# The front of a hybrid state-space and attention layer: small loads on ScalarE's queue, V's raw weights in a buffer of their own, block 2 squared earlier, and K rotated from a swapped copy

## The chip, the cores and the metric

The kernel runs on all 8 cores of one Trainium2 chip, one launch, each core with its own instruction streams for TensorE (PE), VectorE (DVE), ScalarE (ACT), GpSimd (POOL) and SyncE (SP, which here only issues DMAs). The cores exchange nothing: each computes keys, values and the far part of the scan for all tokens, and queries and output for its own 256 tokens. The time is the device time in microseconds (us) of the slowest core.

## What is computed

```
h   = rms_norm(x, norm_g) * (1 + scale) + shift       # scale, shift, gate from silu(c) @ ada_w + ada_b
p   = h @ w_in                                        # columns: K, V, xBC, dt, Q, gates
k   = axial_rope(rms_norm(k_heads, k_norm_g))         # 4 K/V heads of 64; 2048 latent tokens
q   = axial_rope(rms_norm(q_heads, q_norm_g))         # 16 heads, own tokens
o   = softmax(q k^T / 8) v                            # over 2048 latent and 256 context keys
y   = bidirectional chunked SSD scan of conv(xBC), dt # 16 heads, chunks of 128
out = rms_norm(x + gate * (concat(o * silu(g), rms_norm(y * silu(z))) @ w_out), final_g)
# axial_rope: per head 2 halves, each of two quarters of 16: (x1 cos - x2 sin, x2 cos + x1 sin)
```

The context tokens (256) get K without rotation; their entries of the rotation table are 1 and 0, so the same code serves them.

## The kernel before

There are four stages (front, columns, attention, output), with a barrier behind the front. The change touches only `stage_front`. It holds x transposed in SBUF, channels on partitions (8 slices `k` of 128 channels), tokens in five blocks: block 0 of 256 context tokens, blocks 1 to 4 of 512 tokens; in tiles of 128 tokens these are tiles 0-1, 2-5, 6-9, 10-13, 14-17.

The order of work is written by hand for each engine, with semaphores between them; each engine runs its list in order.

- **SyncE** loads, in this order: identity and seven lists of small vectors (`rows`), block 0 of x, the first of four 2 MB chunks of `ada_w`, block 1, the other chunks, K's raw weights (1 MB, `w_raw`), block 2; then waits until K's weights are split (`wk_split`), because V's raw weights come into the same buffer; V's weights, the step columns `dt_w`, bias, gains, rotation tables, blocks 3 and 4.
- **Norm of a block.** ScalarE squares the slices (`squares`, L474). For blocks 0 and 1 TensorE sums each slice over channels with a matrix of ones (L328). For blocks 2 to 4 GpSimd adds the eight squared slices first (`add_over_channels`, L629) and TensorE does one product (`add_whole`, L337). ScalarE takes the root (`token_rms`, L484), VectorE the reciprocal (`token_rstd`, L675), GpSimd multiplies six slices by it (L610), VectorE two (L681).
- **Modulation.** TensorE multiplies silu(c) with the four chunks (L348) and turns the rows (L356); VectorE forms shift and scale. Then ScalarE applies them (`modulate`, L506), makes the high part `h_hi` (L520), and VectorE the low part `h_lo` (`split_h`, L690): every product is done as three products of high and low parts.
- **Per tile n.** TensorE: K products into `acc` (L387 to L389), V products into `fr_v_acc`, then it turns tile n-2 (`turn_tile`, L408). ScalarE: `take(n)`: square of K (L549), copy of K to `raw` (L553), copy of V (L560); `head_rms(n-1)` (L566); `high(n-3)` (L576); a part of the next block's modulation; for some tiles four squares of the block after it. VectorE: `total(n)` (L728), `rotate(n-1)` (L735 to L760), `low(n-3)` (L769), a part of `split_h`, and after the last tile of a block the reciprocal of the block after next. TensorE's K products of tile n wait for `k_taken` of tile n-2, ScalarE's copy waits for `rot_done` of tile n-2, TensorE's turn of tile n-2 waits for `rot_done` of it.

`rotate` before, VectorE: reciprocal of the heads' rms, K times that, times the cosine table into `r1`, the two swapped quarters times the sine table into `r2`, sum.

Names in the profile leave numbers out: `fr_r` is `r1` or `r2`, `staging` is the buffer that holds the chunks and K's raw weights and later the squares of the late blocks, `first_w` holds the squares of blocks 0 and 1.

## Time and profile before

| | |
|---|---|
| median of 3 runs | 955.28 us (955.04 to 959.55) |
| profiled execution, its own time | 959.56 us |
| its span, core 3 (slowest) | 957.7 us |
| spans of cores 0 to 7 | 939.2, 941.5, 954.6, 957.7, 952.5, 956.6, 944.0, 949.4 |
| mean granted TensorE clock, same order | 0.938, 0.941, 0.910, 0.913, 0.908, 0.916, 0.930, 0.929 |
| busy, core 3: PE, DVE, ACT, POOL | 851.6, 665.0, 384.2, 420.1 us |
| the front ends, columns begin | at about 220 us |

The profile is of one execution, and the rows below are of its slowest core, core 3, where nothing else is said. The granted clock is a share of full speed. A row of the timeline gives the start, the time of one or several merged instructions (xcount), and in brackets the idle time ahead of it and what ended it.

### The profile page before, as it was taken

What the parts mean: (1) busy time and instruction counts of PE and PEld (TensorE: products, weight loads), DVE (VectorE), ACT (ScalarE), POOL (GpSimd) and SP (SyncE); (2) the same over time, 40 slices, a digit from 0 to 9 for tenths busy, and PEclk for the clock granted to TensorE, in tenths of its full rate; (3) what the DMA queues carried; (4) which work ended last, traced back from release to release, by engine and by line L of the source; (5) the groups of instructions that cost most, each with busy time, mean ns of one, the idle gap of its engine ahead of it and who ended that gap; (6) DMA issues with size and microseconds to landing.
All of it is one profiled execution on the core that took longest, in us unless ns stands there. A gap on an engine that the chain in (4) does not pass through costs nothing. (4 is left out here: it accounts for less than half of the span.)

```text
span 957.7 us, 12209 instructions; the slowest of 8 cores (939.2 to 957.7 us)
## 1 busy us (share of the span) xinstructions
PE 851.6 (89%) x4585; PEld 641.2 (67%) x4585; DVE 665.0 (69%) x850; ACT 384.2 (40%) x662; POOL 420.1 (44%) x290
## 2 busy tenths in 40 slices
PE   4787888998999999999998779996899999999596
PEld 1267787996888888888788778975344433444385
DVE  1267999762776678666886788576766666876773
ACT  2365764424432233233332534441344343355431
POOL 0416784001144535245455744323155544568350
PEclk9979899999999999999999998875688998999798
DMA  7974112552213230223214795483333435000201
GB/s 216 312 225 151 51 45 83 159 146 55 70 36 78 72 81 30 72 72 84 62 45 101 197 271 138 113 205 121 86 109 74 131 99 138 12 12 7 88 1 44
DMA packets 110373, 97.88 MB, mean 102 GB/s; under 512 B 8649, under 2 KB 95721, under 8 KB 109291
## 3 DMA queue, kind: packets, MB, share of 16 engines
q1 hardware_dynamic: 103563, 91.34, 34.9%
q10 hardware_dynamic: 6752, 5.77, 1.9%
q8 instruction: 36, 0.59, 0.3%
q14 instruction: 22, 0.18, 0.1%
HBM read 82.11 MB, written 14.98 MB: 101 GB/s over the span
## 5 line engine op out<-in xcount | busy, mean ns | idle before, releaser
L1828 DVE SCALAR_TENSOR_TENSOR cm_y<-cm_cells,cols,cm_y 128x1036 f32<-128x1036 f32 (+1 forms) x80 | 147.1, 1839 | 2.8
L2547 ACT ACTIVATE at_prob<-at_ps_s 128x512 f32<-128x512 f32 x144 | 80.6, 596 | 117.8 <-PE at_ps_s L2438 115.8
L2591 DVE TENSOR_REDUCE at_top<-at_ps_max 128x2 f32<-128x1024 f32 (+1 forms) x80 | 85.5, 1112 | 55.0 <-PE at_ps_max L2458 54.5
L2394 POOL TENSOR_TENSOR at_sum_pool<-at_sum_pool,at_prob 128x1024 f32<-128x1024 f32 x32 | 77.5, 2421 | 73.8 <-ACT at_prob L2547 72.6
L813 PE MATMUL acc<-h_hi,cm_w_hi 128*128 128x512 f32 (+2 forms) x280 | 103.7, 370 | 3.1 <-POOL cm_w_lo L1734 3.1
L815 PE MATMUL acc<-h_hi,cm_w_lo 128*128 128x512 f32 (+2 forms) x280 | 101.5, 362 | 0.0
L814 PE MATMUL acc<-h_lo,cm_w_hi 128*128 128x512 f32 (+2 forms) x280 | 101.4, 362 | 0.0
L2485 PE MATMUL at_ps_o<-at_prob,at_v 128*64 128x512 f32 x288 | 85.0, 674 | 0.0
L1947 DVE TENSOR_TENSOR cm_xw<-cm_turn,far_cols 128x512 f32<-128x512 f32 (+1 forms) x48 | 25.2, 550 | 65.3 <-PE cm_turn L1200 49.0
L2438 PE MATMUL at_ps_s<-at_q,at_k_hi 128*128 128x512 f32 x144 | 68.8, 478 | 0.1
L2438 PEld LDWEIGHTS at_ps_s<-at_q,at_k_hi 128*128 128x128 f32 x144 | 29.4, 204 | 58.8 <-ACT at_prob L2547 35.7
L1491 ACT ACTIVATE cm_cells<-acc 128x512 f32<-128x512 f32 (+1 forms) x34 | 18.8, 556 | 122.7 <-PE acc L815 119.7
L610 POOL TENSOR_TENSOR x_low<-x_low,fr_rstd 128x512 f32<-128x512 f32 (+1 forms) x30 | 39.5, 1349 | 54.6 <-DVE fr_rstd L675 54.6
L2438 PE MATMUL at_ps_s<-at_q_shift,at_k_lo 128*128 128x512 f32 x144 | 60.5, 420 | 0.0
L813 PEld LDWEIGHTS acc<-h_hi,cm_w_hi 128*128 128x128 f32 x280 | 52.8, 189 | 11.0 <-POOL cm_w_lo L1734 3.5
L815 PEld LDWEIGHTS acc<-h_hi,cm_w_lo 128*128 128x128 f32 x280 | 52.7, 188 | 8.4
L814 PEld LDWEIGHTS acc<-h_lo,cm_w_hi 128*128 128x128 f32 x280 | 52.9, 189 | 7.6
L813 PE MATMUL cm_acc<-h_hi,cm_w_hi 128*128 128x512 f32 (+2 forms) x144 | 53.6, 372 | 4.8 <-DVEq L2032 3.7
L1734 POOL TENSOR_TENSOR cm_w_lo<-first_w,cm_w_hi 128x1024 fp32r<-128x1024 f32 x16 | 41.4, 2589 | 29.9 <-ACT cm_w_hi L1476 29.9
L2458 PE MATMUL at_ps_max<-at_k_hi,at_q 64*128 64x512 f32 (+1 forms) x80 | 37.0, 527 | 18.9 <-DVE at_top L2591 16.0
L815 PE MATMUL cm_acc<-h_hi,cm_w_lo 128*128 128x512 f32 (+2 forms) x144 | 52.6, 365 | 0.0
L814 PE MATMUL cm_acc<-h_lo,cm_w_hi 128*128 128x512 f32 (+2 forms) x144 | 52.5, 365 | 0.0
(298 smaller groups left out, 2320.5 us busy)
## 6 DMA issues: line engine op xcount, KB each, us to landing
first_w<-in_w_in_dram SPq DMA_DIRECT2D x18, 512.0 KB, 5.1
staging<-in_ada_w_dram SPq DMA_DIRECT2D x4, 2048.0 KB, 24.7
x_low<-in_x_t_dram SPq DMA_DIRECT2D x4, 2048.0 KB, 20.3
ou_early_raw<-in_w_out_dram SPq DMA_DIRECT2D x16, 512.0 KB, 8.5
ow_w_raw<-in_w_in_dram SPq DMA_DIRECT2D x10, 512.0 KB, 6.0
at_k_hi<-k_t SPq DMA_DIRECT2D x8, 576.0 KB, 10.3
fr_ada_gate<-in_ada_w_dram SPq DMA_DIRECT2D x8, 512.0 KB, 4.1
cm_w_raw<-cs_rows SPq DMA_DIRECT2D x16, 256.0 KB, 5.9
```

The lines of the kernel that those rows point to most:

```text
L610: pool.tensor_tensor(x_part(g, k), x_part(g, k), rstd[:, g % 2, 0:BLOCKS[g][1]], ALU.mult).then_inc(x_scaled_pool, 1)
L813: pe.matmul(bank, w_hi[:, k], h_hi[:, k, tok:tok + width], start=(k == 0), stop=False)
L814: pe.matmul(bank, w_hi[:, k], h_lo[:, k, tok:tok + width], start=False, stop=False)
L815: last = pe.matmul(bank, w_lo[:, k], h_hi[:, k, tok:tok + width], start=False, stop=(k == KD - 1))
L1734: pool.tensor_tensor(w_lo_at[lo_slot[i]], w_raw_at[raw_slot[i]], w_hi_at[hi_slot[i]].bitcast(F32), ALU.subtract).then_inc(lo_by_pool, 1)
L1828: dve.scalar_tensor_tensor(out, src[:, k:k + width], tap, out, ALU.mult, ALU.add).then_inc(done, 1)
L2394: pool.tensor_tensor(sum_pool[:], left, pair_of(st.m, q).rearrange("p t c -> p (t c)"), ALU.add).then_inc(pool_added, 1)
L2438: last = pe.matmul(bank, k[:, u * P:(u + 1) * P], x.rearrange("p r t -> p (r t)"), start=first, stop=not first)
L2458: last = pe.matmul(ps_max[:, to:to + width], heads, k_hi[odd * HEAD_DIM:(odd + 1) * HEAD_DIM, g % HI_SLOTS, key:key + width], start=True, ...
L2485: last = pe.matmul(ps_o[odd * ODD:odd * ODD + HEAD_DIM, :], v[:, first + odd, g * HEAD_DIM:(g + 1) * HEAD_DIM], pair_of(m, first // 2)[:, ...
L2547: act.activation(pair_of(st.m, u // 2)[:, u % 2], ps_s[:, (u % 2) * HEADS_Q:(u % 2 + 1) * HEADS_Q], ACT.Exp).then_inc(exp_done, 1)
L2591: dve.tensor_reduce(top[:, r:r + 2, x:x + 1], pair, AX.X, ALU.max).then_inc(chunk_top, 1)
```

## The change

It has four parts, all in the front.

1. The identity and the seven small lists are issued from ScalarE's queue, ahead of everything that ScalarE does, and no longer from SyncE's ahead of x.
2. V's raw weights have a room of their own (that of the gate's chunks, used late), so SyncE issues them right behind K's and ahead of block 2, and does not wait for `wk_split`. The first gate chunk now waits for `wv_split`.
3. The first four squares of block 2 stand between the two halves of block 1's modulation, the last four behind `take(0)` where before the first four stood ahead of `take(0)` and the last four behind it, both in the loop over tiles; their buffer is another part of `staging`.
4. `raw` holds K twice: as it is, and with its quarters swapped (two half copies by ScalarE out of PSUM). VectorE multiplies both by both tables in one product of 512 columns, adds the halves, and multiplies by the heads' reciprocal last: three products or sums where there were five.

The core of the diff:

```diff
@@ sync
-            sync.dma_start(keep["ident"][:], io["ident"]).then_inc(ident_landed, 16)
-            for row, name, view in ((ROW_C, "c", "o (r p) -> (o r) p"), (ROW_CCTX, "c_ctx", "(r p) -> r p"),
...
-                sync.dma_start(rows[row:row + src.shape[0], :], src).then_inc(rows_landed, 16)
             load_x(0)
             load_ada(0)
             load_x(1)
             for n in range(1, CHUNKS):
                 load_ada(n)
             sync.dma_start(w_raw, w_in[:, :, 0:KW]).then_inc(k_landed, 16)
+            sync.dma_start(wv_raw, w_in[:, :, KW:2 * KW]).then_inc(v_landed, 16)
             load_x(2)
-            sync.wait_ge(wk_split, 1)
-            sync.dma_start(w_raw, w_in[:, :, KW:2 * KW]).then_inc(v_landed, 16)
@@ scalar
+            act.dma_start(keep["ident"][:], io["ident"]).then_inc(ident_landed, 16)
...
+                act.dma_start(rows[row:row + src.shape[0], :], src).then_inc(rows_landed, 16)
             modulate(0, range(KD))
-            modulate(1, range(KD))
+            modulate(1, range(4))
+            squares(2, range(4))
+            modulate(1, range(4, KD))
@@ take(n)
+                else:
+                    act.wait_ge(wv_split, 2)
                 act.activation(k_sq[:], k_acc[s][:, 0:KW], ACT.Square).then_inc(k_squared, 1)
                 if n >= RING:
                     act.wait_ge(rot_done, n - RING + 1)
-                act.activation(raw[:, s], k_acc[s][:, 0:KW], ACT.Copy).then_inc(k_taken, 1)
+                for half in range(2):
+                    act.activation(quarters(raw[:, s, 1], half), quarters(k_acc[s][:, 0:KW], 1 - half),
+                                   ACT.Copy).then_inc(k_swapped, 1)
+                act.activation(raw[:, s, 0], k_acc[s][:, 0:KW], ACT.Copy).then_inc(k_taken, 1)
@@ loop over tiles, scalar
                 if n < TILES:
                     take(n)
+                if n == 0:
+                    squares(2, range(4, KD))
@@ rotate(n), vector: behind the reciprocal of hrms
+                dve.wait_ge(k_taken, n + 1)
+                dve.wait_ge(k_swapped, 2 * (n + 1))
+                dve.wait_ge(added, n)
+                dve.wait_ge(rope_scaled, 2 * (g + 1))
+                dve.tensor_tensor(both[:].rearrange("p w (h d) -> p w h d", d=HEAD_DIM),
+                                  raw[:, s].rearrange("p w (h d) -> p w h d", d=HEAD_DIM),
+                                  bcast(rope[:, g % 2, 0, slot], [(MOST * HEAD_DIM, 2), (0, HPB), (1, HEAD_DIM)]),
+                                  ALU.mult).then_inc(both_done, 1)
...
+                dve.tensor_tensor(r1[:, s], both[:, 0], both[:, 1], ALU.add).then_inc(added, 1)
...
+                dve.tensor_tensor(heads(r1[:, s]), heads(r1[:, s]), bcast(hrstd[:, s], [(1, HPB), (0, HEAD_DIM)]),
+                                  ALU.mult).then_inc(rot_done, 1)
-                dve.tensor_tensor(heads(raw[:, s]), heads(raw[:, s]), bcast(hrstd[:, s], [(1, HPB), (0, HEAD_DIM)]),
-                                  ALU.mult).then_inc(n_done, 1)
-                dve.tensor_tensor(heads(r1[:, s]), heads(raw[:, s]),
-                                  bcast(rope[:, g % 2, 0, slot], [(0, HPB), (1, HEAD_DIM)]),
-                                  ALU.mult).then_inc(r1_done, 1)
-                for half in range(2):
...
-                        bcast(t, [(0, HPB), (2 * QUARTER, 2), (1, QUARTER)]), ALU.mult).then_inc(r2_done, 1)
-                dve.tensor_tensor(r1[:, s], r1[:, s], r2[:], ALU.add).then_inc(rot_done, 1)
```

How the instructions stand, at three places. First SyncE's queue behind the start of the program; `x_low` is x, `fr_r` the room of the small lists. Before:

```order
L242 DMA fr_r<-in_ada_b_dram 24x128
L242 DMA fr_r<-in_ssd_norm_g_dram 8x128
L224 DMA x_low<-in_x_t_dram 128x8x256
L228 DMA staging<-in_ada_w_dram 128x8x512
L224 DMA x_low<-in_x_t_dram 128x8x512
L228 DMA staging<-in_ada_w_dram 128x8x512 x3
L248 DMA staging<-in_w_in_dram 128x8x256
L224 DMA x_low<-in_x_t_dram 128x8x512
L252 DMA staging<-in_w_in_dram 128x8x256
L253 DMA fr_k_sq<-in_w_in_dram 128x8x32
L254 DMA fr_dt_bias<-in_dt_bias_dram 128x32
```

Now (line numbers are those of the changed kernel, `fr_ada_gate` is the room that V's raw weights now have):

```order
L229 DMA x_low<-in_x_t_dram 128x8x256
L233 DMA staging<-in_ada_w_dram 128x8x512
L229 DMA x_low<-in_x_t_dram 128x8x512
L233 DMA staging<-in_ada_w_dram 128x8x512 x3
L244 DMA staging<-in_w_in_dram 128x8x256
L245 DMA fr_ada_gate<-in_w_in_dram 128x8x256
L229 DMA x_low<-in_x_t_dram 128x8x512
L247 DMA fr_k_sq<-in_w_in_dram 128x8x32
L248 DMA fr_dt_bias<-in_dt_bias_dram 128x32
```

The eight small loads ahead of x are gone from here, and V's weights went ahead of block 2 (128x8x512).

Then ScalarE's list at the end of block 1's modulation and around the first take; L474 (L471 now) squares, L506 (L503) modulates, L520 (L517) makes the high part. Before:

```order
L506 ACTIVATE x_low<-x_low,shift,scale 128x512
L520 ACTIVATE h_hi<-x_low 128x512 x2
L474 ACTIVATE staging<-x_low 128x512 x4
L549 ACTIVATE fr_k_sq<-acc 128x256
L553 ACTIVATE fr_raw<-acc 128x256
L560 ACTIVATE own_cols<-fr_v_acc 128x288
L474 ACTIVATE staging<-x_low 128x512 x4
L549 ACTIVATE fr_k_sq<-acc 128x256
```

Now:

```order
L517 ACTIVATE h_hi<-x_low 128x512 x2
L471 ACTIVATE staging<-x_low 128x512 x4
L503 ACTIVATE x_low<-x_low,shift,scale 128x512 x2
L517 ACTIVATE h_hi<-x_low 128x512
L503 ACTIVATE x_low<-x_low,shift,scale 128x512
L517 ACTIVATE h_hi<-x_low 128x512
L503 ACTIVATE x_low<-x_low,shift,scale 128x512
L517 ACTIVATE h_hi<-x_low 128x512 x2
L560 ACTIVATE fr_k_sq<-acc 128x256
L565 ACTIVATE fr_raw<-acc 128x8x16 x2
L567 ACTIVATE fr_raw<-acc 128x256
L574 ACTIVATE own_cols<-fr_v_acc 128x288
```

Four squares moved in between the modulations, the other four are still behind the take of tile 0, and each take has two copies of 8x16 columns more.

Last VectorE's list, the rotation of one tile up to the reduction for the next. Before:

```order
L735 RECIPROCAL fr_hrstd<-fr_hrms 128x4
L739 TENSOR_TENSOR fr_raw<-fr_raw,fr_hrstd 128x256
L748 TENSOR_TENSOR fr_r<-fr_raw,fr_rope 128x256
L753 TENSOR_TENSOR fr_r<-fr_raw,fr_rope 128x8x16 x2
L760 TENSOR_TENSOR fr_r<-fr_r 128x256
L769 TENSOR_TENSOR fr_t_lo<-fr_turn,fr_t_hi 128x256
L690 TENSOR_TENSOR h_lo<-x_low,h_hi 128x512 x2
L728 TENSOR_REDUCE fr_hss<-fr_k_sq 128x4
```

Now:

```order
L751 RECIPROCAL fr_hrstd<-fr_hrms 128x4
L757 TENSOR_TENSOR fr_both<-fr_raw,fr_rope 128x512
L766 TENSOR_TENSOR fr_r<-fr_both 128x256
L770 TENSOR_TENSOR fr_r<-fr_r,fr_hrstd 128x256
L780 TENSOR_TENSOR fr_t_lo<-fr_turn,fr_t_hi 128x256
L706 TENSOR_TENSOR h_lo<-x_low,h_hi 128x512 x2
L744 TENSOR_REDUCE fr_hss<-fr_k_sq 128x4
```

Between the reciprocal and the low part of K there are three instructions where there were five.

## Rows read from the trace of the kernel before

**Rows 1.** Busy time by stretch, core 3: start:end, length, engines, clock, DMA share, GB/s.

```profile
4.00:60.00 56.00, 36.78 (x130) 14.72 (x131) 13.66 (x16) 17.82 (x34) 12.88 (x12) 0.89 0.93 280
...
76.00:172.00 96.00, 78.16 (x536) 75.03 (x537) 89.31 (x119) 55.60 (x124) 62.98 (x55) 0.89 0.26 78
...
172.00:216.00 44.00, 43.75 (x325) 41.70 (x324) 30.48 (x70) 13.38 (x39) 2.95 (x8) 1.00 0.51 148
```

**Rows 2.** Timeline of SyncE's queue: start, us of issue, line, what is loaded.

```profile
0.73 0.38 SPq L234 DMA_DIRECT2D ident<-in_ident_dram  x1
...
4.42 0.41 SPq L224 DMA_DIRECT2D x_low<-in_x_t_dram  x1
...
54.04 0.37 SPq L252 DMA_DIRECT2D staging<-in_w_in_dram  x1
```

**Rows 3.** Timeline of ScalarE and TensorE up to the first K product, with waits.

```profile
12.96 0.72 ACT L474 ACTIVATE first_w<-x_low 128x256 f32<-128x256 f32 x2 [5.80 <-DMA x_low<-in_x_t_dram]
...
47.50 5.30 PE L348 MATMUL acc<-staging,silu_c 128*2 128x512 f32 x16 [2.11 <-DMA staging<-in_ada_w_dram]
...
59.69 0.55 PE L387 MATMUL acc<-fr_wk_hi,h_hi 128*128 128x256 f32 x1 [2.69 <-DVE h_lo L690]
```

**Rows 4.** Timeline of TensorE: the rows of the front with a wait.

```profile
76.82 0.38 PE L387 MATMUL acc<-fr_wk_hi,h_hi 128*128 128x256 f32 x1 [1.44 <-ACT fr_raw L553]
...
85.26 1.64 PE L337 MATMUL fr_ss<-staging,fr_ones 128*128 128x512 f32 x2 [2.11 <-POOL staging L629]
...
100.28 0.69 PE L408 MATMUL fr_turn<-ident,fr_r 128*128 128x128 f32 x2 [6.07 <-DVE fr_r L760]
...
132.87 0.41 PE L408 MATMUL fr_turn<-ident,fr_r 128*128 128x128 f32 x2 [3.79 <-DVE fr_t_lo L769]
...
165.80 0.66 PE L408 MATMUL fr_turn<-ident,fr_r 128*128 128x128 f32 x2 [4.47 <-DVE fr_t_lo L769]
```

**Rows 5.** Timeline of VectorE: one period, then rows at places where GpSimd is idle.

```profile
87.66 3.35 DVE L675 RECIPROCAL fr_rstd<-fr_rstd 128x512 f32<-128x512 f32 x1 [2.27 <-ACT fr_rstd L484]
...
93.90 0.98 DVE L739 TENSOR_TENSOR fr_raw<-fr_raw,fr_hrstd 128x256 f32<-128x256 f32 x1
...
96.21 2.62 DVE L753 TENSOR_TENSOR fr_r<-fr_raw,fr_rope 128x128 f32<-128x128 f32 x2
...
98.86 1.37 DVE L760 TENSOR_TENSOR fr_r<-fr_r 128x256 f32<-128x256 f32 x1
...
100.15 2.42 DVE L690 TENSOR_TENSOR h_lo<-x_low,h_hi 128x512 fp32r<-128x512 f32 x2
...
119.78 3.34 DVE L675 RECIPROCAL fr_rstd<-fr_rstd 128x512 f32<-128x512 f32 x1
...
177.45 0.68 DVE L690 TENSOR_TENSOR h_lo<-x_low,h_hi 128x512 fp32r<-128x512 f32 x1
...
210.73 0.42 DVE L748 TENSOR_TENSOR fr_r<-fr_raw,fr_rope 128x256 f32<-128x256 f32 x1
...
211.08 0.48 DVE L753 TENSOR_TENSOR fr_r<-fr_raw,fr_rope 128x128 f32<-128x128 f32 x2
```

**Rows 6.** Timeline of GpSimd: sums of squares, and products over block 2.

```profile
79.51 5.61 POOL L629 TENSOR_TENSOR staging<-staging 128x512 f32<-128x512 f32 x4
...
91.09 8.85 POOL L610 TENSOR_TENSOR x_low<-x_low,fr_rstd 128x512 f32<-128x512 f32 x6 [5.59 <-DVE fr_rstd L675]
```

**Rows 7.** Timeline of ScalarE: squares of block 2, copy of K's tile 0.

```profile
73.91 2.17 ACT L474 ACTIVATE staging<-x_low 128x512 f32<-128x512 f32 x4
...
76.39 0.38 ACT L553 ACTIVATE fr_raw<-acc 128x256 f32<-128x256 f32 x1
```

**Rows 8.** Busy time by stretch, core 3, behind the wait that ends at 100.28.

```profile
100.00:106.00 6.00, 5.72 (x27) 5.72 (x28) 5.90 (x10) 5.74 (x12) 5.60 (x6) 0.50 0.09 25
```

**Rows 9.** Busy time by stretch in the attention stage, core 3, then core 0.

```profile
610.00:620.00 10.00, 10.00 (x65) 8.79 (x65) 4.84 (x9) 5.62 (x10) 4.23 (x2) 0.81 0.39 83
...
610.00:620.00 10.00, 8.48 (x50) 6.16 (x49) 9.77 (x11) 5.61 (x10) 4.46 (x3) 1.00 1.08 254
```

More of the change, by code:

```diff
@@ L150, in stage_front @@
         add_pairs = sb("add_pairs", [ODD + 2, 2])
-        rows = r2[:, 0:P]
+        rows = both[:, 0, 0:P]
         k_acc, v_acc = acc, [bank(f"v_acc{b}") for b in range(2)]
@@ L172, in stage_front @@
          h_hi_done, h_lo_done, rope_scaled,
[L173 removed]
+         k_done, k_squared, k_taken, k_swapped, v_done, v_taken, dt_taken,
          acc_blank, bias_row_landed, gate_added, gate_summed, gate_copied, gate_stored,
[L175 removed]
+         hss_done, rms_done, rstd_done, both_done, added, rot_done, turned, hi_done,
          lo_done, first_hi, first_split, begun) = [sem("fr_" + x) for x in names]
@@ L336, in add_whole @@
                 pe.wait_ge(sq_added, (KD - 1) * (g - ON_PE + 1))
-                pe.matmul(ps_ss[g % 2][:, 0:width], ones[:], sq_late[:, 0, 0:width], start=True,
+                pe.matmul(ps_ss[g % 2][:, 0:width], ones[:], sq_at(g, 0), start=True,
                           stop=True).then_inc(ss_added, 1)
@@ L579, in _ @@
                 for g, first in squares_from.items():
-                    if n in (first, first + 1):
+                    if g > 2 and n in (first, first + 1):
                         squares(g, range(4 * (n - first), 4 * (n - first) + 4))
```

52 lines of the change are left out of this document (25 added, 27 removed).

## Prediction

> **What bounds the kernel now.** I read first the busy time by stretch [rows 1]. From 76 to 172 us TensorE is busy 78.16 of 96 us at a granted clock of 0.89, and VectorE 89.31 of 96. From 172 to 216 us TensorE is busy 43.75 of 44 us at 1.00 while VectorE has 30.48. So the front has a middle part that VectorE sets and an end that TensorE sets. Before 60 us a third thing sets it, the loads: the DMA engines are at 0.93 from 4 to 60 us [rows 1]. The queue of SyncE says why nothing much moves before: `ident` is issued at 0.73 us and the first block of x, behind seven more small loads, at 4.42 us [rows 2]. The consequences follow in order: the squares of block 0 start at 12.96 when x lands, the fourth modulation chunk waits 2.11 us for its load until 47.50, and the first K product runs at 59.69 [rows 3].
>
> Then TensorE's waits in the front [rows 4]: 1.44 us for ScalarE's copy of K's tile 0 (76.82), 2.11 us for GpSimd's sum of squares of block 2 (85.26), 6.07 us for VectorE's rotation of tile 1 (100.28), 3.79 us at tile 5 (132.87), 4.47 us at tile 9 (165.80). After 165.80 it has no wait of note. The rows of VectorE [rows 5] show what it does there: from the reciprocal of block 2 at 87.66 to that of block 3 at 119.78, 32.12 us without a pause, for four tiles. The reader should compare equal instructions: a 128x256 product of two SBUF operands takes 1.37 us at 98.86 and 0.42 us at 210.73; the two quarter products take 2.62 us at 96.21 and 0.48 us at 211.08. At the slow places GpSimd runs six 128x512 products, 8.85 us from 91.09 [rows 6].
>
> **The small loads.** Eight DMA issues leave SyncE's queue ahead of x: 4.42 - 0.73 = 3.69 us. All that follows x on that queue comes 3.7 us sooner, as the stretch to 60 us is a chain of landings. ScalarE pays: eight issues of some 0.46 us each (3.69 / 8), from 0.73 to 4.4 us; behind them are its table load and the silu, which waits for the landed rows anyway, and then the squares, which wait for x, now at 12.96 - 3.7 = 9.3 us. The small loads may land up to there for nothing. Term: **-3.7 us**, between -2 (rows late) and -3.7.
>
> **V's raw weights.** They were issued at 54.04, after the split of K's weights freed their room [rows 2]; now they stand ahead of block 2 of x. 1 MB at the 280 GB/s of [rows 1] is some 3.7 us, so block 2 lands as late as before, when it is wanted at about 65 us. VectorE's split of V stands where it stood, behind the low parts of block 0, and its other operand, the step columns, queues behind block 2 and moves up with the end of the wait for the split. Term: 0, cover some 3 us; if the step columns came late, V's first product and all behind it would be late by that much.
>
> **Block 2's squares.** ScalarE ran four squares (2.17 us, 73.91) and then took tile 0, then four more [rows 7]. Now the first four stand between the halves of block 1's modulation, so they are still ahead of the take: they move that nowhere. The take itself gets two half copies before `k_taken`. No row has a 128x128 copy out of PSUM; the nearest, the 128x256 copy, takes 0.38 us [rows 7] and two of it would add 0.76, nothing at all would be the lower bound; half the columns, so I take 0.45. TensorE's tile 2 starts at 76.82 - 3.7 + 0.45 = 73.6 and its products end at 80.0 (before 85.26 - 2.11 = 83.15). GpSimd had 5.61 us of adds from 79.51 behind the second four squares [rows 6]. Its first three adds now run under block 1's modulation, the second four squares follow tile 0's take at 73.8, and their sums are there at some 74.5 + 0.3 + 5.6 = 80.4. The matmul over them starts at 80.4 and not at 85.26: **-4.9 us** in all, of which -3.7 is the loads. The bounds are -4.0 (GpSimd held up by the scaling of the tables, whose load must land first) and -5.3 (TensorE itself). All that hangs on the block's reciprocal at 87.66 moves with it.
>
> **The rotation.** Five products of two SBUF operands become three, one of them twice as wide. In the window of GpSimd's products the five took 100.15 - 93.90 = 6.25 us [rows 5]. Three at the contended step, the first 0.98 and then 1.37 twice, take 3.7; the wide one may take a part more (128x512 in such a window: 2.42 / 2 = 1.21, so no more than the step). Tile 1's rotation is thus 2.5 us (6.25 - 3.7) shorter, between 1.8 and 2.9. Outside such windows the five take 0.42 + 0.42 + 0.48 + 0.42 = 1.74 and the three 0.68 + 0.42 + 0.42 = 1.52 (the wide one from the 0.68 of a free 128x512) [rows 5]: 0.2 a tile.
>
> For a whole period of 32.12 us neither price holds alone. GpSimd's window has its length whatever VectorE does (six products in 8.85 us, then seven sums of 5.61 / 4 = 1.40 us, and two table products), and VectorE gets one product through per GpSimd instruction. With eight products fewer, later ones move into the window, so what leaves the period is eight at the free price: 8 x 0.42 = 3.4, less 4 x 0.26 for the wider one = 2.3. ScalarE must supply those later ones and has 0.45 more per tile. I take **-1.9 us a period**, between -0.8 (free price of four tiles) and -3.4, and there are two periods, from block 2's reciprocal to block 4's. TensorE's wait at tile 9 is ended by the rotation in the window after it: sum -4.9 - 2 x 1.9 - 2.5 = **-11.2 us**. At tile 5 it is -9.3, and its wait there shrinks to 2. From 165.80 on TensorE is the bound and works as before, so the columns, attention and output stages start 11.2 us sooner.
>
> The added row of waits on VectorE (the wide product for the two half copies and for the sum of the tile before) adds nothing: that sum is older than a tile, and the copies stand before the one that it waited for already. Behind `take(0)`'s new wait for V's split are the copies of tile 0; V's first products wait for the same split and end before the take (the wait of TensorE at 76.82 is for the take, [rows 4]), so it is free.
>
> The Trainium skill bears on the price of contention. The page "SBUF — State Buffer", section "Who interferes with whom", has it that a VectorE product of two SBUF inputs and a GpSimd instruction that reads SBUF take turns under an exclusive lock, the loser blocked for the whole instruction. By that a pair would cost 1.40 + 0.42 = 1.8 us, and five 9.1. Here the steps are 1.37 and GpSimd's six take 8.85 / 6 = 1.475 against 5.61 / 4 = 1.40 [rows 5, 6]: VectorE waits, GpSimd hardly. By the lock, the period would shrink only by the shorter hold, 4 x 0.2 = 0.9, and the sum be -9.2 at the same rotation price.
>
> **The sum and its frame.** The profiled execution took 959.56 us (span 957.7), the median of the three is 955.28; the sum is made in the profiled one, so 948.4 there and 955.28 - 11.2 = **944.1 us** as the median.
>
> **Rivals.**
> - *Only the start is won.* ScalarE becomes the pace: its two strided copies cost 0.38 or more each, and modulation and heads come late, so VectorE's shorter rotation ends in a wait for `hrms` or `h_hi`. For it: ScalarE is in order and the take of a tile now holds 0.76 more. Against it: VectorE has 93% in that stretch [rows 1] and ScalarE much less (55.60 of 96). Then -4.9 stays: 950.4.
> - *The small rows land late.* They share the DMA engines with x now. If they came at 12 us, the squares of block 0 would stand where they did; the landing of the later chunks would still gain. A loss of 0 to 2: 945 to 946. The Trainium skill, "DMA: Bandwidth & Descriptors", section "Issuing engines are not separate DMA queues", says that queues of several engines run on the same 16 DMA engines and interleave, and save only issue time. Here the issue time is the whole term.
> - *TensorE's clock is won too.* After the 6.07 us wait the granted clock is 0.50 from 100 to 106 us [rows 8], that is 1.2 GHz, so those six us hold three us of work, and there are three waits of that kind. At shorter waits part of it may stay away, and the part after 165.80 counts: 3 to 5 us more, 940.
> - *Slower.* In the attention stage core 3 has a clock of 0.81 while TensorE is busy 10.00 of 10 us, core 0 has 1.00 [rows 9]. Ten us at 0.81 are worth 1.9 us. If the denser front left the slowest core 59 us longer at that level, the gain would be gone; from 84 us on the kernel is slower by over 0.5%, some 961. Nothing ties that level to the front but that it differs between cores with equal work.
>
> **How the numbers follow.** A difference of 0.5% (4.8 us) is about what a measurement of this kernel tells from none. The forecast (941 to 947) has 0.58, only the start 0.18, late rows 0.07, the clock too 0.11, slower 0.06. The range, 938 to 951, takes in the start alone and the clock. Only the start lies at the 0.5% bound (950.5), half on either side. So faster 0.85, same 0.10, slower 0.05.
>
> **What would show it.** In the profile after: x's first issue at 0.7 and the squares of block 0 at 9.3; the first K product at 56.0; the matmul over block 2's sums at 80 to 81 with a wait under 1; VectorE's tile 1 rotation in three instructions of 3.8 us, and TensorE's turn of tile 1 at 92 to 93; its turn of tile 9 at 154.6 or so; from reciprocal to reciprocal 30.2; the end of the front 11 us sooner. I am wrong if the rows land after 9.3 and the first K product is not 3.7 sooner, if the half copies take over 0.4 each, if VectorE waits for ScalarE in the periods, or if the stages behind the front take another time than they did.

## The result, and the profile after

The changed kernel takes 951.88 us (median of 20 runs, 941.52 to 1015.98), the kernel before 954.85 us beside it (20 runs, 949.37 to 968.52). The ratio is 0.9946, interval [0.9925, 0.9968]: 0.54% or some 5 us faster, where 11.2 were forecast and 938 to 951 was the range. Executions in which one die was slowed stand in these medians, but in no ratio, mean span or time below, and of the profiles only those of e1 and e3 are of such an execution.

Each profile is one execution, and its cores differ by several us, so the stages are read as means over the eight cores (from the timeline of each core, us from the start):

| starts of | before | after | moved | forecast |
|---|---|---|---|---|
| ScalarE's squares of block 0 | 11.07 | 13.16 | +2.09 | -3.7 |
| fourth modulation chunk | 45.51 | 43.91 | -1.60 | -3.7 |
| first K product | 55.91 | 54.07 | -1.84 | -3.7 |
| GpSimd's scaling of the tables | 68.81 | 68.05 | -0.76 | |
| matmul over block 2's sums | 82.72 | 82.15 | -0.57 | -4.9 |
| its wait | 3.35 | 4.09 | +0.74 | under 1 |
| reciprocal of block 2 | 85.12 | 84.55 | -0.57 | -4.9 |
| reciprocal of block 3 | 117.25 | 116.17 | -1.08 | -6.8 |
| reciprocal of block 4 | 150.21 | 147.76 | -2.45 | -8.7 |
| columns stage | 217.91 | 212.09 | -5.82 | -11.2 |

So the columns stage starts 5.8 us sooner and the kernel ends 5.2 us sooner (0.54% of 955): the miss is there when the front ends. The mean span of the two profiled executions fell by more, from 949.4 to 941.7 us, so the gain itself is known to some 2 us only. Core 1 is now the slowest:

```profile
core 0: 945.6 us, clock 0.923
core 1: 950.5 us, clock 0.920
...
core 7: 932.2 us, clock 0.944
```

The means hide a pattern that the prediction did not look for. In the kernel before, x was issued at 4.42 us on the odd cores and at 3.76 on the even ones, and the squares of block 0 started at 12.5 to 13.0 on the odd cores and already at 9.2 to 9.8 on the even ones. Core 0, to be put beside core 3 in [rows 2] and [rows 3]:

```profile
3.76 0.40 SPq L224 DMA_DIRECT2D x_low<-in_x_t_dram  x1
9.77 0.72 ACT L474 ACTIVATE first_w<-x_low 128x256 f32<-128x256 f32 x2 [3.64 <-DMA x_low<-in_x_t_dram]
```

| mean of four cores, before and after | odd cores | even cores |
|---|---|---|
| first K product | 57.47, 53.15 | 54.35, 54.98 |
| GpSimd's scaling of the tables | 71.42, 67.69 | 66.19, 68.41 |
| reciprocal of block 2 | 87.79, 83.84 | 82.45, 85.26 |

The start is won on the odd cores, of which core 3 is one, and lost on the even ones. At the columns the odd cores are 9.7 us sooner, the even ones 2.0. The spans show the same over more executions: in the batch of e10 the kernel before has 948.9 us in the mean of its odd cores and 945.6 of its even ones (15 executions), the changed kernel 938.1 and 938.4 (6). Why the odd cores get x late is not shown.

At the start, SyncE's queue issues x at 0.73 us, as forecast (4.42 in [rows 2]). Yet the squares of block 0 stand behind the silu. First the queue of SyncE, core 1 (start, us of issue, line, what is loaded), with V's weights (L245) and block 2 ahead of the step columns (L247) and the small table loads:

```profile
0.73 0.44 SPq L229 DMA_DIRECT2D x_low<-in_x_t_dram  x1
...
31.35 6.79 SPq L245 DMA_DIRECT2D fr_ada_gate<-in_w_in_dram  x1
38.19 4.27 SPq L229 DMA_DIRECT2D x_low<-in_x_t_dram  x1
42.50 4.26 SPq L247 DMA_DIRECT2D fr_k_sq<-in_w_in_dram  x1
46.80 7.14 SPq L248 DMA_DIRECT2D fr_dt_bias<-in_dt_bias_dram  x1
53.98 0.60 SPq L250 DMA_DIRECT2D fr_gains<-in_k_norm_g_dram  x1
54.62 1.08 SPq L253 DMA_DIRECT2D fr_gains<-in_k_norm_g_dram  x2
55.74 1.91 SPq L237 DMA_DIRECT2D fr_rope<-in_rope_dram  x2
```

The timeline of ScalarE on the same core (a bracket is the idle time ahead of a row and what ended it), then TensorE's first row, which turns the small rows:

```profile
4.68 0.79 ACTq L527 DMA_DIRECT2D fr_both<-in_ssd_norm_g_dram  x1
...
12.74 0.22 ACT L530 ACTIVATE silu_c<-cols 128x16 f32<-128x16 f32 x1 [5.96 <-DVE cols L685]
12.87 0.70 ACT L471 ACTIVATE first_w<-x_low 128x256 f32<-128x256 f32 x2
```

```profile
PE fr_v_acc L315 <- DMA fr_both<-in_ssd_norm_g_dram: 11.9, 1, 11.9
```

The rows landed at 11.9 us, not by 9.3. Before, on core 3, they had the DMA engines to themselves and were there at 6.1 us, and x ended the wait at 12.96 [rows 3].

Next, how GpSimd comes to block 2's sums, core 1. Its timeline, and TensorE's rows that answer to [rows 4]:

```profile
71.25 2.28 POOL L634 TENSOR_TENSOR fr_rope<-fr_rope,fr_gains 128x128 f32<-128x128 f32 x4 [26.09 <-DMA fr_rope<-in_rope_dram]
73.49 4.39 POOL L645 TENSOR_TENSOR staging<-staging 128x512 f32<-128x512 f32 x3
...
78.23 5.46 POOL L645 TENSOR_TENSOR staging<-staging 128x512 f32<-128x512 f32 x4
...
90.08 9.68 POOL L626 TENSOR_TENSOR x_low<-x_low,fr_rstd 128x512 f32<-128x512 f32 x6 [6.17 <-DVE fr_rstd L691]
```

```profile
83.84 2.05 PE L334 MATMUL fr_ss<-staging,fr_ones 128*128 128x512 f32 x2 [7.88 <-POOL staging L645]
96.99 0.69 PE L405 MATMUL fr_turn<-ident,fr_r 128*128 128x128 f32 x2 [3.54 <-DVE fr_r L770]
...
129.06 0.41 PE L405 MATMUL fr_turn<-ident,fr_r 128*128 128x128 f32 x2 [1.92 <-DVE fr_t_lo L780]
...
160.63 0.41 PE L405 MATMUL fr_turn<-ident,fr_r 128*128 128x128 f32 x2 [1.92 <-DVE fr_t_lo L780]
```

GpSimd had nothing to do for 26 us, until the table landed. All seven adds of block 2 therefore run behind it, in a row, and TensorE stands for 7.88 us. What the load waited for shows in the DMA strip of 50 to 70 us, core 1, in 40 slices of half a us (busy tenths of the 16 DMA engines, and GB/s):

```profile
DMA  8977899998997311000000000000000013339999
GB/s 248 258 221 209 291 242 254 299 277 269 262 224 164 90 44 29 1 0 0 6 9 7 3 4 3 4 6 5 4 3 3 3 30 95 103 133 277 360 379 378
```

For eight us, 58 to 66, the engines move single figures of GB/s and are busy for less than a tenth. What is under way then are the last small loads, repeated over 128 partitions. The table, and x and weights behind it in the queue, follow only then. This hole is not new. The two loads of swapped quarters stand in the kernel before as well, and so does the hole (core 1, 58 to 78 us):

```profile
GB/s 387 349 251 118 37 23 1 22 9 1 8 5 4 3 6 5 6 5 5 3 3 3 3 4 3 6 101 325 397 395 381 393 385 377 377 356 365 324 307 365
```

Counted over the eight cores, slices at 9 GB/s or less take 5.9 us before and 5.3 us after (between 46 and 76 us).

Last, VectorE's period, core 1, whose rows answer to [rows 5]:

```profile
86.64 3.35 DVE L691 RECIPROCAL fr_rstd<-fr_rstd 128x512 f32<-128x512 f32 x1 [8.49 <-ACT fr_rstd L481]
...
92.75 1.37 DVE L757 TENSOR_TENSOR fr_both<-fr_raw,fr_rope 128x512 f32<-128x512 f32 x1
94.15 1.37 DVE L766 TENSOR_TENSOR fr_r<-fr_both 128x256 f32<-128x256 f32 x1
95.56 1.37 DVE L770 TENSOR_TENSOR fr_r<-fr_r,fr_hrstd 128x256 f32<-128x256 f32 x1
96.86 3.45 DVE L706 TENSOR_TENSOR h_lo<-x_low,h_hi 128x512 fp32r<-128x512 f32 x2
...
118.26 3.34 DVE L691 RECIPROCAL fr_rstd<-fr_rstd 128x512 f32<-128x512 f32 x1
```

Tile 1's rotation takes 96.86 - 92.75 = 4.1 us (6.25 before, 3.7 forecast). The low parts behind it take 3.45 us for two, against 2.42 at 100.15 in [rows 5], and from reciprocal to reciprocal it is 31.62 us, against 32.12. Where that gain goes shows in the same stretch grouped by instruction. Before, core 3 (87.66 to 119.78), then after, core 1 (86.64 to 118.26); the columns are busy us, mean ns of one, idle before:

```profile
L690 DVE TENSOR_TENSOR h_lo<-x_low,h_hi 128x512 fp32r<-128x512 f32 x8 | 8.1, 1064 | 0.0
L753 DVE TENSOR_TENSOR fr_r<-fr_raw,fr_rope 128x128 f32<-128x128 f32 x8 | 4.7, 631 | 0.0
L748 DVE TENSOR_TENSOR fr_r<-fr_raw,fr_rope 128x256 f32<-128x256 f32 x4 | 4.0, 1010 | 0.1
L760 DVE TENSOR_TENSOR fr_r<-fr_r 128x256 f32<-128x256 f32 x4 | 3.6, 905 | 0.1
L739 DVE TENSOR_TENSOR fr_raw<-fr_raw,fr_hrstd 128x256 f32<-128x256 f32 x4 | 3.4, 844 | 0.1
```

```profile
L706 DVE TENSOR_TENSOR h_lo<-x_low,h_hi 128x512 fp32r<-128x512 f32 x8 | 10.5, 1356 | 0.0
L757 DVE TENSOR_TENSOR fr_both<-fr_raw,fr_rope 128x512 f32<-128x512 f32 x4 | 5.0, 1253 | 0.0
L770 DVE TENSOR_TENSOR fr_r<-fr_r,fr_hrstd 128x256 f32<-128x256 f32 x4 | 4.0, 1008 | 0.1
L766 DVE TENSOR_TENSOR fr_r<-fr_both 128x256 f32<-128x256 f32 x4 | 4.0, 1006 | 0.1
```

The rotation fell from 8 x 0.631 + 4 x (1.010 + 0.905 + 0.844) = 16.1 us to 4 x (1.253 + 1.008 + 1.006) = 13.1, so by 3.0. The eight low parts, which the change doesn't touch, rose from 8.5 to 10.8, by 2.3. The rise is all in five of them, and these five stood in GpSimd's time before, too. Before (core 3), the three behind tile 2's rotation and the first rows of GpSimd behind its sums, then after (core 1):

```profile
107.59 3.75 DVE L690 TENSOR_TENSOR h_lo<-x_low,h_hi 128x512 fp32r<-128x512 f32 x3
112.46 1.81 POOL L618 TENSOR_TENSOR fr_rope<-fr_rope,fr_gains 128x256 f32<-128x256 f32 x2
```

```profile
105.34 5.08 DVE L706 TENSOR_TENSOR h_lo<-x_low,h_hi 128x512 fp32r<-128x512 f32 x3
111.58 2.04 POOL L634 TENSOR_TENSOR fr_rope<-fr_rope,fr_gains 128x256 f32<-128x256 f32 x2
```

From its first product (91.09 and 90.08) to these rows GpSimd takes 21.4 us before and 21.5 after. In that time VectorE starts 19 two-operand instructions before and 15 after, and in both kernels it comes out at the same place, at the first product of tile 3's rotation. Four instructions fewer bought nothing there. The period's 0.5 us are won behind the window (7.32 us before, 6.68 after).

### The profile page after: what moved, and what is told of

Same layout as the page of the kernel before. It is cut to its first block and busy times, and to the rows that moved or that the text cites. A ratio compares the mean times of both kernels' runs of the same rounds, so it can differ in the third digit from the quotient of the medians.

```text
span 950.5 us, 12216 instructions; the slowest of 8 cores (932.2 to 950.5 us)
## 1 busy us (share of the span) xinstructions
PE 841.7 (89%) x4585; PEld 631.4 (66%) x4585; DVE 661.2 (70%) x814; ACT 389.8 (41%) x698; POOL 426.8 (45%) x290
## 5 line engine op out<-in xcount | busy, mean ns | idle before, releaser
L626 POOL TENSOR_TENSOR x_low<-x_low,fr_rstd 128x512 f32<-128x512 f32 (+1 forms) x30 | 42.0, 1432 | 50.2 <-DVE fr_rstd L691 50.2
```

Of the source, the lines that this page charges most:

```text
L626: pool.tensor_tensor(x_part(g, k), x_part(g, k), rstd[:, g % 2, 0:BLOCKS[g][1]], ALU.mult).then_inc(x_scaled_pool, 1)
```

## The experiments

Each ratio is to the kernel before, timed on the same chip in the same batch. The intervals are some 0.4% wide either way, as large as many of the effects, so the starts over the eight cores decide. The changed kernel, profiled twice (the result and e10), gave 84.55 and 84.57 us for the reciprocal of block 2 and 212.09 and 213.37 for the columns stage: so 1.3 us at the columns can be the spread of one kernel. In e10 cores 2 and 3 had a granted clock of 0.80 from 84 to 176 us; e1 and e3 have 0.89 to 0.98 there on all cores, as the changed kernel has (0.91 to 0.98). "r2" is the mean start of block 2's reciprocal, "columns" that of the columns stage.

| kernel | ratio [interval] | tables | wait for sums | r2 | columns |
|---|---|---|---|---|---|
| before | 1 | 68.81 | 3.35 | 85.12 | 217.91 |
| changed (result) | 0.9946 [0.9925, 0.9968] | 68.05 | 4.09 | 84.55 | 212.09 |
| e1 rows back | 0.9934 [0.9897, 0.9970] | 68.83 | 1.63 | 85.78 | 214.60 |
| e2 tables on ScalarE's queue | 0.9926 [0.9885, 0.9967] | 52.38 | 0.16 | 86.84 | 214.83 |
| e3 rotation alone | 0.9905 [0.9869, 0.9941] | 68.36 | 1.95 | 84.59 | 212.44 |
| e4 V late | 0.9919 [0.9881, 0.9957] | 64.96 | 1.51 | 81.76 | 210.26 |
| e6 squares back | 0.9887 [0.9833, 0.9942] | 66.48 | 2.30 | 83.81 | 210.97 |
| e7 quarters on the chip | 0.9881 [0.9835, 0.9926] | 63.97 | 2.13 | 81.97 | 209.34 |
| e8 two narrow products | 0.9946 [0.9903, 0.9989] | 67.41 | 2.95 | 83.90 | 213.60 |
| e9 three repairs | 0.9897 [0.9846, 0.9948] | 61.90 | 0.80 | 80.68 | 207.87 |
| e10 changed, again | 0.9922 [0.9888, 0.9957] | 67.90 | 3.87 | 84.57 | 213.37 |
| e11 rotation back | 0.9963 [0.9938, 0.9987] | 66.15 | 2.44 | 82.64 | 216.82 |
| e12 V late, quarters on the chip | 0.9880 [0.9855, 0.9904] | 62.10 | 0.75 | 81.24 | 208.44 |
| e13 = e9 with squares back | 0.9884 [0.9846, 0.9922] | 62.67 | 1.79 | 81.80 | 208.81 |

**e1, the small rows back on SyncE's queue.** The eight issues stand ahead of x again.

```diff
-            act.dma_start(keep["ident"][:], io["ident"]).then_inc(ident_landed, 16)
+            sync.dma_start(keep["ident"][:], io["ident"]).then_inc(ident_landed, 16)
 ...
             load_x(0)
```

> The changed kernel with the identity and the seven small lists issued from SyncE's queue ahead of x again (part 1 undone). If the start is worth what the trace of the change shows (first K product 54.1 us in the mean of the cores against 55.9), the first K product comes at about 56 and the columns begin at about 214 against 212.1, 2 us slower than the change. If instead the small lists landing at 12 us on ScalarE's queue cost as much as the earlier x gives, first K product and columns stay where they are within 0.5 us. By the prediction's term of 3.7 us the columns would begin at 215.8.

The first K product came at 57.23, 3.2 us later than with the move, the columns at 214.6, 1.2 to 2.5 later. In the kernel before and in e3, with the rows on the same queue, it came at 55.91 and 55.47, so the move is worth 1 to 3 us at the first K product, not 3.7, and some of that is gone by the columns. The parting of the cores is back as well: squares of block 0 at 12.6 to 12.9 on the odd ones, at 9.2 to 10.0 on the even ones. Part of it is lost at once: the wait for the sums is 1.63 here and 4.09 with the move.

**e2, the table loads early, on ScalarE's queue behind the small rows.**

```diff
-            sync.dma_start(dt_bias[:], ...)
+            act.dma_start(dt_bias[:], ...)
 (and the gains, their swapped quarters, and rope 0 and 1)
```

> The changed kernel with the step bias, the gains and the first two rotation tables issued from ScalarE's queue, behind the small lists, and not from SyncE's behind block 2 of x. If the landing of the tables, which GpSimd needs ahead of its sums for block 2, is what ate the gain: GpSimd scales the tables before 55 us, TensorE's wait for the sums of block 2 (0.8 to 8.1 us on the cores) is gone or under 1 us on all, block 2's reciprocal is at 79 to 81 on every core (now 84.6 in the mean), and the columns begin 4 to 5 us sooner, at 207 to 208; ratio to before some 0.989. If GpSimd's own pace or ScalarE's is the reason, the reciprocal stays at 84.6 and so does the rest.

The wait for the sums is gone (0.16). That alone doesn't show that the late tables were its cause, since TensorE came to it only at 84.8 in place of 78.1; e7 and e12 show it, where TensorE was not late. The fourth chunk comes at 49.34 and not at 43.91, and the sum is a loss. The strip of the first 40 us, core 1, in slices of one us, shows what small loads beside bulk do:

```profile
GB/s 0 8 178 349 296 139 240 256 333 315 313 266 223 229 178 128 84 127 101 139 253 331 371 357 308 332 369 352 340 309 324 365 305 350 367 326 371 354 295 315
```

From 14 to 20 us it is at 84 to 178 GB/s for bulk and all. The price of these loads isn't hidden by an early issue, only moved.

**e3, the rotation alone** in the kernel before (part 4 with its buffers, nothing else).

> The kernel before with the rotation from the swapped copy alone (part 4). If the parts are independent as the two traces suggest: up to block 2's reciprocal nothing moves (85.1 in the mean), from there to block 4's reciprocal 63.2 us against 65.1, from there to the columns 64.3 against 67.7, so the columns begin 5 us sooner, at 212.7, and the time is 5 us under before (ratio 0.995), all of what the whole change gives. If the two half copies cost ScalarE as much as VectorE saves without the earlier start, under 2 us.

Columns at 212.44, the same as with all four parts. r2 stands 0.5 before that of before, the periods are 31.61 each.

**e4, V's weights behind block 2 and the split of K's**, in their own room.

```diff
-            sync.dma_start(wv_raw, w_in[:, :, KW:2 * KW]).then_inc(v_landed, 16)
             load_x(2)
+            sync.wait_ge(wk_split, 1)
+            sync.dma_start(wv_raw, w_in[:, :, KW:2 * KW]).then_inc(v_landed, 16)
```

> The changed kernel with V's raw weights issued behind block 2 and behind the wait for the split of K's weights, as before, still into their own room (the order of part 2 undone). If the tables' landing is what counts, it comes later by what the queue waits: tables scaled at 70 in the mean (68.0 now), block 2's reciprocal 2 us later, columns at 214. If V's room was worth nothing and cost nothing, all within 0.5 us of the change. If V ahead of block 2 hurts, the columns begin sooner.

The tables come 3.1 us sooner, r2 2.8, the columns 1.8 or more. V's early issue, priced at 0, costs that. Against the kernel before, the tables are now 3.85 us sooner, which is the 3.7 that the prediction gave to the whole queue. How the order does it isn't shown: V's 1 MB stands ahead of the small loads in both.

**e6, block 2's first four squares behind the whole of block 1's modulation.**

```diff
-            modulate(1, range(4))
+            modulate(1, range(KD))
             squares(2, range(4))
-            modulate(1, range(4, KD))
```

> The changed kernel with block 2's first four squares behind all of block 1's modulation, as before (part 3 undone; the last four stay behind the first take). If GpSimd's sums for block 2 are held by the landing of the tables (68 us in the mean) and not by the squares, nothing moves: block 2's reciprocal 84.5, columns at 212 within 1 us. If the early squares do what the prediction gave them (1.2 us), the reciprocal comes 1.2 us later or more.

No loss without the early squares (columns 210.97, about the spread sooner): GpSimd, which should have used them, was waiting for its tables.

**e7, the swapped gains made by two copies on GpSimd** in place of the two loads of 64-byte pieces.

```diff
-                sync.dma_start(quarters(gains[:, 1], half),
-                               swap[:, :, 1 - half].broadcast_to([P, 2, QUARTER])).then_inc(gains_landed, 16)
+                pool.tensor_copy(quarters(gains[:, 1], half), quarters(gains[:, 0], 1 - half)).then_inc(gains_swapped, 1)
```

> The changed kernel with the two loads of the swapped quarters of the gain (2 x 128 x 2 runs of 64 bytes) left out and made by two copies on GpSimd from the gain that is there. The computation is the same. If the quiet hole in the loads (4 to 10 GB/s from 57 to 66 us) is the time of these small broadcast loads, it becomes some 4 to 5 us shorter: tables scaled at 63 to 64 in the mean instead of 68, block 2's reciprocal at 80 to 81 instead of 84.6, columns at 208. If the hole is that of the bias or of the first gain load, or of the large loads ahead, all stays within 1 us.

Tables 4.1 us sooner, r2 2.6, columns 2.75 or more. The stretch at 9 GB/s or less shrinks from 5.3 to 1.4 us in the mean of the cores, so the hole is the time of these two loads. Thirty-two KB cost about as much as V's early megabyte. They are not part of the change, though: the kernel before has them too, so this is a gain beyond it and not one given back.

**e8, the wide product as two of 256 columns.**

```diff
-                dve.tensor_tensor(both[:] ..., raw[:, s] ..., ...)
+                for w in range(2):
+                    dve.tensor_tensor(heads(both[:, w]), heads(raw[:, s, w]), ...)
```

> The changed kernel with the 512 column product of the rotation split into two of 256 columns: four instructions on VectorE a tile and not three, the same elements. If VectorE gets one product of two SBUF operands through per GpSimd instruction whatever its width, as the prediction had it, the rotation of a tile in GpSimd's window is 1.4 us longer (5.6 and not 4.2) and a period 0.5 to 1.5 us longer than 31.6. If what counts is how long such a product holds the port, GpSimd's six products come back from 9.7 towards 8.9 us and the period is 31.6 or less.

Tile 1's rotation takes 5.23 us (98.21 - 92.98 below, core 1) instead of 4.1, and the two low parts behind it 2.42 instead of 3.45:

```profile
92.98 2.49 DVE L758 TENSOR_TENSOR fr_both<-fr_raw,fr_rope 128x256 f32<-128x256 f32 x2
95.51 1.37 DVE L766 TENSOR_TENSOR fr_r<-fr_both 128x256 f32<-128x256 f32 x1
96.92 1.37 DVE L770 TENSOR_TENSOR fr_r<-fr_r,fr_hrstd 128x256 f32<-128x256 f32 x1
98.21 2.42 DVE L706 TENSOR_TENSOR h_lo<-x_low,h_hi 128x512 fp32r<-128x512 f32 x2
```

GpSimd's six products come back from 9.68 to 9.13 us. The period is 31.8 against 31.6. An instruction fewer is worth a step of 1.1 us where it stands, and the whole period hardly sees it.

**e9, three repairs:** V late (e4), quarters on the chip (e7), and the silu with the turn of the small rows behind the squares of block 0.

> The changed kernel with three repairs: V's weights issued behind block 2 and the wait for K's split as before, the swapped quarters of the gain made on the chip, and ScalarE's silu and TensorE's turn of the small lists behind the squares of block 0. By the theory that the loads' order and the small broadcasts took the gain: squares of block 0 at 9 to 10 on all cores, first K product at 52.5, tables scaled at 60, block 2's reciprocal at 78 to 79, columns at 206 to 207 (the change 212.1, before 217.9), time 11 us under before, ratio 0.988. If the repairs do not add up, between 208 and 210.

Squares of block 0 at 10.28, r2 at 80.68 and the columns at 207.87, 10.0 us ahead of before. The first K product stays at 54.08, as in the changed kernel (54.07), where 52.5 was expected: that the squares stood behind the silu is not what held it.

**e10, the changed kernel unaltered, for comparison.**

> The changed kernel once more, unaltered, so that the next three are compared with it on one chip. Both theories expect its ratio of 0.995 to the kernel before again, between 0.992 and 0.997, and over the eight cores a mean start of the columns stage near 212.1 us with block 2's reciprocal near 84.5.

**e11, only the rotation undone** (five products, one copy).

> Only the rotation is undone: VectorE runs the old five products and ScalarE copies each K tile once; small rows on ScalarE's queue, V's weights early and the early squares stay. Theory A (the rotation is the part that pays, the other three pay next to nothing together): block 2's reciprocal at 84.0 to 84.5, as in the changed kernel or 0.5 sooner as the half copies go; periods of 32.1 to 33.0 us again; the columns at 217 to 218 in the mean, as in the kernel before, and a ratio of 0.999 to 1.003. Rival (the parts share one gain, and whichever is alone gets it, since the small broadcast loads take back what is over): the columns at 213 to 215 and a ratio of 0.996.

Columns at 216.82: 3.5 to 4.7 later than with the new rotation, 1.1 before those of before. r2 came sooner than expected (82.64), since tile 0's take lacks the half copies and the tables were earlier. The periods are 32.12 and 32.93 again. Together with e3: the rotation brings 3.5 to 5.5 us, the three other parts together 1.1 or less.

**e12, V late and the quarters on the chip.**

> V's raw weights stand behind block 2 and behind the split of K's again, in their own room, and the two loads of swapped gains are two copies on GpSimd. Theory A (the quiet hole of the DMA engines under the small broadcast loads, behind V's early bulk, is what took the start's gain): block 2's reciprocal at 80.5 to 81.5 against 84.5, TensorE's wait for its sums under 1 us, the columns at 208.5 in the mean and all cores under 211; ratio to the changed kernel 0.996. Rival (the small lists' late landing holds the start): no better than either repair alone, columns at 209.5 to 210.

r2 at 81.24, wait 0.75, columns at 208.44 and none over 211.24. The strip of 46 to 66 us, core 1, no longer falls to single figures. A dip at 52.5 us is left, where SyncE had waited for the split of K's weights (V's are issued at 51.59), and one of some 2.5 us from 57.5:

```profile
GB/s 309 236 330 336 344 303 283 274 324 348 332 238 184 98 23 27 197 289 313 356 348 367 226 162 53 66 28 16 17 100 179 250 312 313 299 287 287 324 258 274
```

It is the fastest to the kernel before, 0.9880 [0.9855, 0.9904], where the changed one has 0.9922 [0.9888, 0.9957] in the same batch; these two intervals overlap, and the starts (r2 3.3 us sooner, columns 3.65 or more) decide.

**e13, e9 with the squares back.**

> The earlier kernel with three repairs (V late, gains swapped by GpSimd, silu behind block 0's squares), and with block 2's squares behind the whole of block 1's modulation. There TensorE's wait for the sums was 0.8 us in the mean. Theory A (GpSimd is late only by the tables; with the tables early at 61.9, the early squares now do their work): undoing them puts GpSimd's adds behind four later squares, block 2's reciprocal at 82.5 to 84 against 80.7, the columns 2 us later, at 210. Rival (ScalarE's early squares never pay, because they delay the modulation of block 1 by as much): block 2's reciprocal at 80.0 to 80.7 and the columns at 207.5 to 208.

r2 1.1 us later than in e9 (81.80, 80.68) and the wait 1.79 against 0.80. With the tables early the squares do what they were forecast to do, for 1.1 us (forecast 1.2). At the columns the difference, 0.9, is within the spread.

**e14 and e15, what the rotation is worth where GpSimd has little to do.** In both, GpSimd's seven sums of squares of each block from 3 on work on 8 columns, so that the norms of those blocks are wrong; e15 has the old rotation.

```diff
+                        c = BLOCKS[g][1] if g == 2 else 8
-                        pool.tensor_tensor(sq_at(g, 0), sq_at(g, 0), sq_at(g, k), ALU.add).then_inc(sq_added, 1)
+                        pool.tensor_tensor(sq_at(g, 0)[:, 0:c], sq_at(g, 0)[:, 0:c], sq_at(g, k)[:, 0:c],
+                                           ALU.add).then_inc(sq_added, 1)
```

> The changed kernel, with GpSimd's seven sums of squares of every block from block 3 on cut from 512 to 8 columns: the instructions and their waits stay, the work in them goes (the norms of those blocks are then wrong). Theory A (a period is GpSimd's work, through which VectorE gets one product per GpSimd instruction of 1.3 to 1.6 us, and behind it the rest at the free price): about seven VectorE products fall from 1.4 to 0.42 us, so the period, 31.6 us, shrinks to 25 to 27, where TensorE's own 25 us are near. Rival (it is the number of GpSimd instructions that VectorE alternates with, or ScalarE's rate, that sets the period): 30 to 31.6.

> The same cut of GpSimd's sums, with the old rotation in five products. Theory A: with the sums in full the two rotations stood 0.5 us apart in the first period (32.12 and 31.60), as the low parts took up what the rotation left in GpSimd's time. With the sums cut there is less of that time, and the products that go are priced nearer to free, eight at 0.42 less four at 0.26: the period is 1 to 2.3 us longer than with the three products. If TensorE ends both periods, they are alike within 0.3. Rival (the rotation is worth 0.5 whatever GpSimd does): 0.5.

Times 938.50 and 944.99 us against 949.96, one execution each. The periods are 27.64 and 27.02 with the new rotation, 30.24 and 30.08 with the old: 2.6 and 3.1 apart, where the full sums left 0.5 and 1.4. The new rotation's period, 25 to 27 expected, is 27.6 and 27.0, and the difference is theory A's or more, but not by its reason. The only wait of TensorE in the period is now the one at tile 1, the first row of e14 (core 3; the reciprocal stood at 85.65), the second of e15 (core 3; 81.35):

```profile
96.01 0.69 PE L405 MATMUL fr_turn<-ident,fr_r 128*128 128x128 f32 x2 [3.51 <-DVE fr_r L772]
```

```profile
93.97 0.69 PE L405 MATMUL fr_turn<-ident,fr_r 128*128 128x128 f32 x2 [6.30 <-DVE fr_r L775]
```

TensorE sets the pace of the rest (in e15 it is busy in 20.70 of the 27 us from 86 to 113, and 6.30 are this wait), and VectorE waits for what it hands over, in e15 for 5 us (1.58, 1.92, 0.54, 1.24). So there one rotation a period, that of tile 1 in GpSimd's window, is paid in full: 12.62 us from reciprocal to turn in e15, 10.36 in e14.

## Why the prediction missed

The direction and the place were right: the gain is in the front. Of 11.2 us, 5.8 came. Two steps failed. The start's -4.9 came as -0.57, because the tables that GpSimd needs did not come sooner with the queue and because half of the cores had no late start to win. The rotation's -1.9 in the first period came as -0.51, because VectorE got fewer instructions through in GpSimd's window and not later ones. Step by step:

**The small loads (-3.7): half, -1.84.** x is issued at 0.73 as said. The sum was read on core 3, where x had landed at 12.96, and taken for every core. On the odd cores the first K product did come 4.3 us sooner (2.6 in e10), on the even ones it came 0.6 later (0.2 sooner in e10), since these had x at 9.2 to 9.8 already. The bound "rows late" happened as well, since they share the DMA engines with x: landed at 11.9, not by 9.3. Here the Trainium skill, "DMA: Bandwidth & Descriptors", section "Issuing engines are not separate DMA queues", bears it out: queues of several engines interleave on the same 16 DMA engines. The trace agrees, 6.1 against 11.9 us for the same rows. The rival of late rows had the right mechanism and a chance of 0.07, but it expected a small loss from the squares that then stand behind the silu, and e9 shows none from that at the first K product.

**V's weights (0, cover 3 us): a failed step.** The cover was read for V and its step columns, and not for the small table loads, which stand behind them in the same queue and on which GpSimd's scaling waits. All that follows x was to come 3.7 us sooner; the tables came 0.76 sooner. With V behind block 2 again (e4) they come 3.85 sooner, the reciprocal of block 2 3.4 and the columns 7.7, so the term was 1.8 us or more at the columns and not 0.

**Block 2's squares (-4.9 in all at the reciprocal, got -0.57): failed with it.** The step took GpSimd's first three adds to run under block 1's modulation. The bound of -4.0 named the right risk ("GpSimd held up by the scaling of the tables, whose load must land first") but took the tables to move with the queue. They did not, so all seven adds still ran behind them (e6 shows the early squares worth nothing there, e13 that they are worth 1.1 us once the tables are early). With V late and without the two loads of swapped quarters r2 moves 3.9 (e12), and with the silu behind the squares too 4.4 (e9). Part of that is more than the change could have brought, as the kernel before has these two loads as well.

**The half copies (0.45): right.** The pair takes 0.44 us at 68.85 on ScalarE, core 1:

```profile
68.85 0.44 ACT L565 ACTIVATE fr_raw<-acc 128x128 f32<-128x128 f32 x2
```

**The rotation (-1.9 a period, got -0.51 and -1.37): oversized.** In the window 4.1 us against 3.7 forecast, a step of 1.37 for each of three. But the count for the period was wrong. It held that GpSimd's window has a fixed length, that VectorE gets one product through per GpSimd instruction, and that later ones therefore move into the window, so that what leaves the period is priced free, 2.3 us. The length was right, 21.4 and 21.5 us. The rest was not: VectorE got 19 instructions through before and 15 after, and no later one moved in. What the rotation left was taken up by the five low parts behind it, 6.17 us before and 8.53 after. GpSimd's six products took 9.68 us instead of 8.85 [rows 6], its seven sums less. Why the low parts cost 1.7 us each now and 1.2 before is not shown. The mean of both periods, 0.94, lies near the 0.9 that the prediction worked out for an exclusive lock, but the lock isn't shown by that: a pair would take 1.8 us by it, and the step is 1.37. e14 and e15 show the other side: 2.6 and 3.1 are to be had once GpSimd's sums are out of the way. What splits the 0.5 and the 1.37 of the two periods is left open.

**The last part (-2.5, got -3.4): undersized.** The wait at tile 9 fell from 4.47 to 1.92 on the slowest cores. The granted clock may be the rest, but no run shows it apart. It was 0.87 to 0.91 from 84 to 176 us on all eight cores before, and is 0.91 to 0.98 after. The rival of the clock, forecast at 3 to 5 us, was real in the records and at most some 1 us in time. Behind the first turn the clock still fell: on core 1 the wait there was 3.54 us (6.07 on core 3 before), and the six us behind it have 0.56, against 0.50 in [rows 8]:

```profile
97.00:103.00 6.00, 6.00 (x30) 6.00 (x31) 5.97 (x6) 6.00 (x16) 5.86 (x5) 0.56 0.08 25
```

The rival "only the start is won" fell the other way round: in the mean the start was lost and the rotation won. ScalarE did not become the pace; VectorE goes through its period without a pause.

## What to carry to other kernels

For each load that moves, ask who waits for the loads behind it in the queue. Give a small broadcast load a price by its time, not its bytes: two loads of 16 KB cost some 4 us of nearly idle DMA engines here. Before a gain read on one core is added up, see whether the other cores have the same row: here half of them had x 3 us sooner all along. Cutting work out of an engine that alternates with another one in shared memory can give back less than its instructions took; find where the other engine's window ends, and whether the first one comes out of it at another place than before. An edit that prepares work for an engine is worth nothing while that engine waits for something else, as e6 and e13 show from both sides.

## What the runs showed of the hardware that was not expected

Behind the bulk, small loads repeated over 128 partitions leave the 16 DMA engines at 1 to 9 GB/s, for 5.9 us in the mean of the cores before and 5.3 in the changed kernel; without the two of 64 bytes a piece it is 1.4 us (e7). Beside bulk, small loads and tables on a second queue went with a fall from over 300 to 84 to 178 GB/s for some six us (e2). With eight small loads ahead of x on SyncE's queue, the odd cores had x some 3 us later than the even ones (before, e1, e3); with them on ScalarE's queue the cores no longer part that way. A 128x512 product of GpSimd took 1.48 us before, 1.52 in e8 and 1.61 in the changed kernel. VectorE's step against it was 1.37 us for the 128x256 products and for the 128x512 one at 92.75, but 1.7 us for the low parts of 128x512 behind it.
